# A two-block transformer kernel: chunk-by-chunk hand-over between GEMM stages, reordered at eight stage boundaries

### Which function is being tuned?

```python
def first_block(x, p, ...):                       # layer a, then layer b
    h = mixer_a(x, ...)  or  mixer_b(x, ...)      # in-projection, attention, (o * silu(gate)) @ w_o
    x = layer_norm(ALPHA * x + h, ln_g[i], ln_b[i])
    x = x + (p[i] @ w_ple[i]) * sigmoid(x @ w_ple_gate[i])

def second_block(x, c, ...):
    mod = silu(c) @ w_mod + b_mod                 # six rows: shift, scale, gate for each half
    h = rmsnorm(x, pre_mix_g) * (1 + scale_a) + shift_a
    proj = h @ w_in                               # latent attention and two recurrent scans on its parts
    mix = concat([attn_out, rec_out]) @ w_out
    x = x + gate_a * rmsnorm(mix, post_mix_g)
    h = rmsnorm(x, pre_mlp_g) * (1 + scale_m) + shift_m
    y = square(relu(h @ w_up)) @ w_down
    x = x + gate_m * rmsnorm(y, post_mlp_g)
```

### What was edited?

It has eight parts.
1. `STAGES`: four modulation tiles go from a_idx (its third and fourth unit) to a_out.
2. PE's `arriving`: the transposes of chunk c+1 stand in the middle of the quarter that multiplies chunk c (a new parameter `middle` of `quarter`), so the first product comes directly after the first chunk's transposes.
3. ACT and DVE get a common helper `arriving` for the seams with four chunks: normalise chunk c, then the columns; DVE's low parts of the third and the fourth quarter stand behind chunks 0 and 3.
4. `norm_and_embed`: DVE makes the next stage's first two low parts ahead of the last addition, and none between variance and reciprocal; ACT makes the third high part ahead of the root.
5. The ple stages and the two gates: the last Sigmoid or Silu stands ahead of the next stage's third high part; in ple0 and ple1 the embedding's last small product stands ahead of the last quarter. In layer b some of the softplus work moves behind the gate's stage.
6. Mixer to mlp: `mix_gain` multiplies the mixer's output by `x_pg` in chunks ahead of the statistics (chunks 0 and 1 behind addition 5, chunk 2 behind addition 6, chunk 3 behind the statistics). After the reciprocal, eight instructions (output times 1/std plus residual) stand where there were eight multiplications and four additions. ACT's squares wait for each half chunk.
7. mlp's first two low parts: the first goes between additions 6 and 7, the second ahead of the wait for the squares.
8. The memset of the MLP's sum goes; its first use copies in place of adding.

The diff, with unchanged lines left out:

```diff
@@ -65,8 +65,8 @@
 STAGES = [
-    ("a_idx", 4, (0, 0, 2, 2), 4, 276), ("a_qkv", 6, (2, 2, 2, 2, 2, 2), 4, 512), ("a_gate", 4, (2, 2, 2, 2), 4, 512),
-    ("a_out", 4, (0, 0, 0, 2), 4, 512), ("ple0", 4, (0, 2, 2, 2), 4, 512),
+    ("a_idx", 4, (0, 0, 0, 0), 4, 276), ("a_qkv", 6, (2, 2, 2, 2, 2, 2), 4, 512), ("a_gate", 4, (2, 2, 2, 2), 4, 512),
+    ("a_out", 4, (0, 2, 2, 2), 4, 512), ("ple0", 4, (0, 2, 2, 2), 4, 512),
     ("b_kvq", 6, (0, 3, 3, 3, 2, 2), 4, 512), ("b_gate", 4, (2, 2, 2, 2), 4, 512), ("b_out", 4, (0, 2, 2, 2), 4, 512),
@@ -936,7 +936,8 @@
-    gemm("a_gate", keep(m.pa, 3072, ACT.Silu), late=1, aside=a_scores_aside)
+    gemm("a_gate", keep(m.pa, 3072, ACT.Silu), late=2, aside=a_scores_aside)
+    high_unit("a_out", 0, [2])
@@ -968,24 +969,28 @@
     def norm_and_embed(name_out, name_ple, layer):
-        gemm(name_out, nothing, late=2)
+        gemm(name_out, nothing, late=1)
         std(layer + 1)
-        high_unit(name_ple, 0, [2])
-        high_columns(0, 6)
-        high_unit(name_ple, 0, [3])
-        high_columns(12, 2)
+        arriving(name_ple)
...
-        gemm(name_ple, gate, late=1)
+        gemm(name_ple, gate, late=2)
+    def arriving(name):
+        high_columns(0, 4)
+        high_unit(name, 0, [3])
+        high_columns(8, 4)
     norm_and_embed("a_out", "ple0", 0)
-    high_columns(0, 6)
+    high_columns(0, 2)
+    high_unit("b_kvq", 0, [2])
+    high_columns(4, 2)
     high_unit("b_kvq", 0, [3])
-    high_columns(12, 2)
+    high_columns(8, 4)
     gemm("b_kvq", keep(m.pb, 0))
@@ -1028,7 +1033,7 @@
             logs((0, 1))
-        if b == 13:
+        if b == 14:
             logs((2, 3))
@@ -1036,7 +1041,8 @@
-    gemm("b_gate", keep(m.pb, 3072, ACT.Silu), late=1, aside=softplus_aside)
+    gemm("b_gate", keep(m.pb, 3072, ACT.Silu), late=2, aside=softplus_aside)
+    high_unit("b_out", 0, [2])
     weights(0)
@@ -1048,10 +1054,9 @@
+    high_unit("c_f", 0, [2])
     std(3)
-    high_columns(0, 6)
-    high_unit("c_f", 0, [3])
-    high_columns(12, 2)
+    arriving("c_f")
     act.wait_ge(m.s_res_stored, 16)
@@ -1249,20 +1254,15 @@
     act.activation(m.x_sc[:], m.x_sc[:], ACT.Identity, bias=1.0).then_inc(m.s_x_scale, 1)
+    high_unit("mlp", 0, [0, 1])
     std(5)
+    high_unit("mlp", 0, [2])
     for c in range(4):
-        act.wait_ge(m.s_x_added, c + 1)
         for rb in range(RB):
+            act.wait_ge(m.s_x_added, 2 * c + rb + 1)
             act.activation(m.mix[:, rb, 512 * c:512 * c + 512], m.res[:, rb, 512 * c:512 * c + 512], ACT.Square, accum_out=m.x_sq[:, rb, c:c + 1]).then_inc(m.s_x_sq, 1)
-        if c < 2:
-            high_unit("mlp", 0, [c])
     std(6)
-    high_unit("mlp", 0, [2])
-    high_columns(0, 6)
-    high_unit("mlp", 0, [3])
-    high_columns(12, 2)
+    arriving("mlp")
     mlp = PLAN["mlp"]
@@ -1424,6 +1424,15 @@
+    def arriving(normalise, following):
+        for c in range(4):
+            normalise(c)
+            if c in (0, 3):
+                low_unit(following, 0, [3 if c else 2])
+            low_columns(4 * c, 2)
@@ -1510,7 +1519,8 @@
-    gemm("a_gate", late=1, aside=a_scores_aside)
+    gemm("a_gate", late=2, aside=a_scores_aside)
+    low_unit("a_out", 0, [2])
@@ -1561,14 +1571,14 @@
-        gemm(name_out, add, late=4)
+        gemm(name_out, add, late=2)
         lane.sync()
...
         dve.tensor_scalar(m.msq[:, 0:RB], m.mv[:, 0:RB, 1], LN_EPS, None, ALU.add).then_inc(m.s_var_ready, 1)
-        low_unit(name_ple, 0, [0])
         dve.wait_ge(m.s_rows_landed, 32 * (layer + 1))
         inverse_std(layer + 1)
-        for c in range(4):
+        def layer_normed(c):
             x = [m.res[:, rb, chunk(c)] for rb in range(RB)]
@@ -1576,15 +1586,14 @@
                 lane.n["y"] += 1
-            if c < 2:
-                low_unit(name_ple, 0, [c + 1])
-            low_columns(4 * c, 2)
-            if c == 2:
-                low_unit(name_ple, 0, [3])
+        arriving(layer_normed, name_ple)
         dve.wait_ge(m.s_y_ready, lane.n["y"])
...
             u, s = 2 * i + k, st.s0 // 2 + i
+            if (layer, u) == (0, 3):
+                low_columns(0, 2)
             product_done(st, i, k)
@@ -1606,12 +1615,13 @@
-        gemm(name_ple, embed, late=1)
+        gemm(name_ple, embed, late=2)
     norm_and_embed("a_out", "ple0", 0)
-    low_columns(0, 6)
+    low_unit("b_kvq", 0, [2])
+    low_columns(4, 2)
     low_unit("b_kvq", 0, [3])
-    low_columns(12, 2)
+    low_columns(8, 4)
     gemm("b_kvq")
@@ -1661,11 +1671,12 @@
             magnitudes(3)
-        if b >= 14:
-            softplus(b - 12)
-    gemm("b_gate", late=1, aside=softplus_aside)
+    gemm("b_gate", late=2, aside=softplus_aside)
     less_later(0)
+    softplus(2)
+    softplus(3)
+    low_unit("b_out", 0, [2])
     less_later(1)
@@ -1681,27 +1692,24 @@
-    def normed(x, gain, shift, out, following, left):
-        for c in range(4):
+    def normed(x, gain, shift, out, following):
+        def scaled(c):
             for rb in range(RB):
...
             lane.n["y"] += 1
-            if c < left:
-                low_unit(following, 0, [c + 1])
-            low_columns(4 * c, 2)
-            if c == 2:
-                low_unit(following, 0, [3])
+        arriving(scaled, following)
...
     inverse_std(3)
-    normed(m.res, m.c_g1, m.c_sh, m.c_h, "c_f", 0)
+    normed(m.res, m.c_g1, m.c_sh, m.c_h, "c_f")
@@ -1953,26 +1961,33 @@
     low(om, 1, [3])
-    for b in range(5, 8):
-        add_mix(b)
-    def into_residual(y, gain, done):
-        for c in range(4):
-            for rb in range(RB):
-                lane.did(stt(y[:, rb, chunk(c)], y[:, rb, chunk(c)], m.rstd[:, rb:rb + 1], gain[:, chunk(c)], ALU.mult, ALU.mult))
-            lane.sync()
-            ins = dve.tensor_tensor(m.res[:, :, chunk(c)], m.res[:, :, chunk(c)], y[:, :, chunk(c)], ALU.add)
-            ins.then_inc(done, 1)
+    add_mix(5)
+    def mix_gain(c):
+        x = m.mix[:, :, chunk(c)]
+        lane.did(dve.tensor_tensor(x, x, m.x_pg[:, chunk(c)].unsqueeze(1).broadcast_to((P, RB, 512)), ALU.mult))
+    dve.wait_ge(m.s_x_gains, 1)
+    lane.sync()
+    mix_gain(0)
+    mix_gain(1)
+    add_mix(6)
+    lane.sync()
+    mix_gain(2)
+    low_unit("mlp", 0, [0])
+    add_mix(7)
     lane.sync()
...
     mean_square()
+    mix_gain(3)
     dve.wait_ge(m.s_res2_landed, 16)
     inverse_std(5)
-    dve.wait_ge(m.s_x_gains, 1)
-    into_residual(m.mix, m.x_pg, m.s_x_added)
-    low_unit("mlp", 0, [0])
+    lane.sync()
+    for c in range(4):
+        for rb in range(RB):
+            x = m.res[:, rb, chunk(c)]
+            stt(x, m.mix[:, rb, chunk(c)], m.rstd[:, rb:rb + 1], x, ALU.mult, ALU.add).then_inc(m.s_x_added, 1)
+    low_unit("mlp", 0, [1])
@@ -1981,10 +1996,9 @@
     dve.wait_ge(m.s_rows2_landed, 64)
-    normed(m.res, m.x_g1, m.x_sh, m.mix, "mlp", 2)
-    lane.link(dve.memset(m.y[:], 0.0))
+    normed(m.res, m.x_g1, m.x_sh, m.mix, "mlp")
@@ -2020,7 +2034,9 @@
                 y = m.y[:, :, chunk(k - 4)]
-                dve.tensor_tensor(y, y, m.g[:, 2 * (k % 2):2 * (k % 2) + 2, :], ALU.add).then_inc(m.s_g_free[k % 2], 1)
+                products = m.g[:, 2 * (k % 2):2 * (k % 2) + 2, :]
+                ins = dve.tensor_tensor(y, y, products, ALU.add) if q else dve.tensor_copy(y, products)
+                ins.then_inc(m.s_g_free[k % 2], 1)
                 if last:
@@ -2046,10 +2062,12 @@
-    def quarter(st, u, j, pair, x0, first, last, xh=m.xh, xl=m.xl):
+    def quarter(st, u, j, pair, x0, first, last, xh=m.xh, xl=m.xl, middle=None):
...
         for kk in range(st.kq):
+            if middle and kk == st.kq // 2:
+                middle()
             for rb in range(RB):
@@ -2118,20 +2136,18 @@
-            def product(j):
-                for b in range(2):
-                    pe.wait_ge(m.s_t_free[b], (n + 2 * j + 2 + 1 - b) // 2 + 1)
-                quarter(st, 0, j, 0, 4 * j, j == 0, j == 3)
-            for c in range(4):
+            def arrive(c):
...
                     blocks(bank_for_columns(), lambda kt, rb: x[:, rb, T * q + P * kt:T * q + P * kt + P])
-                if c:
-                    product(c - 1)
-            product(3)
+            arrive(0)
+            for c in range(4):
+                for b in range(2):
+                    pe.wait_ge(m.s_t_free[b], (n + 2 * c + 2 + 1 - b) // 2 + 1)
+                quarter(st, 0, c, 0, 4 * c, c == 0, c == 3, middle=(lambda: arrive(c + 1)) if c < 3 else None)
             lane.n["y"] += y_total
@@ -2299,7 +2315,15 @@
-        gemm(name_ple, embed, arriving(m.res, 8, 2))
+        def embed_first(u):
+            if u == 0:
+                embed(0)
+        def embed_aside(b):
+            if b in (7, 11, 14):
+                embed(b // 4)
+        gemm(name_ple, embed_first, arriving(m.res, 8, 2), embed_aside)
```

### What does the profiler show before the change?

How to read it: one execution, slowest core, us unless ns; L and a number is a source line. 1 busy time by engine, 2 the same in 40 slices (tenths; PEclk the granted TensorE clock), 3 DMA queues, 4 the chain that set the end, 5 groups by cost and what they waited for, 6 DMA issues and landing times.

```text
span 2335.7 us, 24553 instructions
## 1 busy us (share of the span) xinstructions
PE 2201.6 (94%) x10387; PEld 1834.3 (79%) x10387; DVE 1445.4 (62%) x1382; ACT 1014.6 (43%) x991; POOL 24.5 (1%) x39
## 2 busy tenths in 40 slices
PE   8999989799999998897999998995999999999997
PEld 8778878677888677776878988884888888888886
DVE  6768655655765756676876676458544544644555
ACT  5443653333345733332444555543443443443432
POOL 0000000000000000000000000010000000000000
PEclk9999999899999999898999999997999999999999
DMA  8867628465986537466962333463755755755753
GB/s 323 326 225 277 236 100 310 162 219 182 332 301 245 198 127 310 164 269 228 367 247 99 119 111 138 144 270 100 260 183 195 259 191 193 257 185 194 268 182 126
DMA packets 73693, 503.58 MB, mean 216 GB/s; under 512 B 8752, under 2 KB 9328, under 8 KB 16240
## 3 DMA queue, kind: packets, MB, share of 16 engines
q1 hardware_dynamic: 73296, 501.92, 59.4%
q10 hardware_dynamic: 288, 0.10, 0.0%
HBM read 497.74 MB, written 4.24 MB: 215 GB/s over the span
## 4 chain that ended last, share of the span: by engine, by line
PE 86%; DVE 6%; ACT 4%; DMA 2%; issue 1%; SPq 0%; POOL 0%; DVEq 0%; POOLq 0%; ACTq 0%
PE products L2058 66%; PE products L2480 9%; ACT w_high L808 2%; PE transposed L2102 2%; DVE w_low L1322 2%; PE aside L2298 1%; PE transposed L2409 1%; DMA raw<-in_w_a_idx 1%; DVE raw L1336 1%; PE transposed L2145 1%; DMA raw<-in_w_c_f 1%; PE aside L2145 1%; PE products L2351 0%; DVE residual L1577 0%; DVE residual L1574 0%
## 5 line engine op out<-in xcount | busy, mean ns | idle before, releaser
L1322 DVE TENSOR_TENSOR w_low<-raw,w_high 128x2048 fp32r<-128x2048 f32 (+3 forms) x360 | 799.5, 2223 | 686.0 <-ACT w_high L808 685.4
L808 ACT ACTIVATE w_high<-raw 128x2048 fp32r<-128x2048 f32 (+3 forms) x360 | 669.1, 1859 | 964.6 <-PE products L2058 854.8
L2058 PE MATMUL products<-w_high,x_high 128*128 128x512 f32 (+2 forms) x2032 | 792.1, 390 | 18.0 <-DVE w_low L1322 13.2
L2058 PE MATMUL products<-w_low,x_high 128*128 128x512 f32 (+2 forms) x2032 | 783.0, 385 | 0.0
L2058 PE MATMUL products<-w_high,x_low 128*128 128x512 f32 (+2 forms) x2032 | 782.7, 385 | 0.0
L2058 PEld LDWEIGHTS products<-w_high,x_high 128*128 128x128 f32 x2032 | 387.0, 190 | 92.9 <-issue 20.7
L2058 PEld LDWEIGHTS products<-w_high,x_low 128*128 128x128 f32 x2032 | 385.9, 190 | 74.7
L2058 PEld LDWEIGHTS products<-w_low,x_high 128*128 128x128 f32 x2032 | 386.4, 190 | 73.5 <-issue 1.4
L1336 DVE SCALAR_TENSOR_TENSOR raw<-raw,cond_row 128x2048 f32<-128x2048 f32 x96 | 219.3, 2284 | 2.8 <-DMA raw<-in_w_mod 2.8
L2058 PE MATMUL products<-w_high,u_high 128*128 128x512 f32 x512 | 200.0, 391 | 0.0
L2058 PE MATMUL products<-w_high,u_low 128*128 128x512 f32 x512 | 199.3, 389 | 0.0
(11 more groups left out here) (378 smaller groups left out, 1507.7 us busy)
## 6 DMA issues: line engine op xcount, KB each, us to landing
raw<-in_w_mlp SPq DMA_DIRECT2D x128, 1024.0 KB, 4.9
raw<-in_w_mod SPq DMA_DIRECT2D x96, 1024.0 KB, 5.0
raw<-in_w_ple SPq DMA_DIRECT2D x32, 1024.0 KB, 5.6
raw<-in_w_a_qkv SPq DMA_DIRECT2D x24, 1024.0 KB, 6.1
raw<-in_w_b_kvq SPq DMA_DIRECT2D x24, 1024.0 KB, 5.8
raw<-in_w_a_gate SPq DMA_DIRECT2D x16, 1024.0 KB, 5.9
raw<-in_w_a_out SPq DMA_DIRECT2D x16, 1024.0 KB, 6.5
raw<-in_w_b_gate SPq DMA_DIRECT2D x16, 1024.0 KB, 5.6
```

What stands on the lines that cost most here:

```text
L808: act.activation(m.hi[:, slot(st, u, j), 0:n], m.raw[:, RAW_SLOT[at], 0:n], ACT.Copy).then_inc(m.s_w_high, 1)
L1322: dve.tensor_tensor(m.lo[:, r, 0:n], m.raw[:, RAW_SLOT[at], 0:n], m.hi[:, r, 0:n].bitcast(F32), ALU.subtract).then_inc(m.s_raw_used, 1)
L2058: ins = pe.matmul(bank, x[:, x0 + kk, a], wt[(slice(None),) + w], start=first and kk == 0 and n == 0, stop=last and kk == st.kq - 1 and n ...
```

### How fast was the old version?

| what | value |
|---|---|
| median of 3 runs | 2335.7 us (2335.06 to 2338.01) |
| profiled execution | 2337.45 us, of which the span is 2335.7 us |
| mean granted TensorE clock | 0.971 |
| PE / DVE / ACT / POOL busy | 2201.6 / 1445.4 / 1014.6 / 24.5 us |
| chain of work that ended last | PE 86%, DVE 6%, ACT 4%, DMA 2% |

### What was expected?

PE, busy 94% of the span, was taken as the bound, leaving its idle time and slow matmuls at seams to win. Eight terms sum to 42.0 us off the profiled 2337.45, giving 2295.5, stated as 2295; range 2286 to 2307.

### Faster or slower?

Change in run time: -1.6%.

The changed kernel takes 2299.15 us (median, 2298.47 to 2299.30) against 2335.66 before: 36.5 less, ratio 0.9841 with a 95% interval of 0.9824 to 0.9858. The forecast was 2295, that is 41 less than the median, with a range of 2286 to 2307. The profiled execution took 2299.21, with a span of 2297.4, so the two spans lie 38.3 apart.

What follows compares the result with a forecast made beforehand.

Steps and rivals of the forecast that it cites:

- Seams as the place of the gain: Seams between stages: PE waits there, then its matmuls run for a while at a lower clock; five seams gain 1.75 to 10.2.
- rivals 3 and 4: PE stops in the middle of every quarter: 2342, chance 0.02; saved time all taken by a later wait: 2337, chance 0.02.
- The layer norms: Seams into ple0 and ple1: earlier transposes and first product, then 25.4 to the unit's end; 10.2 us less each.
- I take 1.2: Unit behind a seam's wait: the lower clock costs 1.2 us on top of 24.2 without waits, giving 25.4.
- c_f and mlp: Seams ple1 into c_f and mixer into mlp: units end earlier, by 6.6 us (5 to 7.5) and 7.1 (5.5 to 10.1).
- POOL's block: Mixer into mlp: the first scaling is blocked by POOL's two-SBUF-input product until 1572.3; without the block the seam gains 10.1.
- Rival 1: Mixer into mlp: POOL blocks nothing or is done earlier, so 45 us less in all, 2292; chance 0.12.
- a_idx, the gates and b_kvq: Smaller terms: a_idx into a_qkv 3.5 us less, a_gate 1.1, b_gate 1.5, ple0 into b_kvq 1.75.
- a_out pays nothing for its tiles: a_out: the four moved modulation loads cost nothing, as b_out already carries this pattern inside an unbroken 81.63 us.
- Rival 2: Behind the seams, later weight loads give part back at c_f, b_kvq, a_idx and elsewhere: 28 us less, 2309; chance 0.10.

Runs made afterwards that it cites:

- pool_halves: The changed kernel with POOL's second gain product in two halves, each started with the product that DVE's additions 6 and 7 take from PSUM: 2295.86 us, ratio 0.9830.

### Why was the prediction right, and where its terms were off?

- *Seams as the place of the gain.* Right: nearly all of it lies in the named windows. No wait took the place of the removed ones, and rivals 3 and 4 didn't happen: PE never stops in the middle of a quarter for more than a moment, since DVE's chunk comes in time. The sum is nearer to the result than its terms are: those of the two norms and of c_f were 5.0 too large, those of a_idx, the gates and b_kvq 2.8 too small, and 1.65 went in a stretch that no term names.
- *The layer norms* (8.3 and 7.7 for 10.2). The steps to the first product held to a tenth. What was mis-sized is the unit: it took 27.3 and 27.6 from first product to end, not 25.4. Of this 0.55 is the unit at full speed, 24.75 where I had 24.2, since eight transposes in its middle take 1.0 and not 0.8. The rest is "I take 1.2" for what the clock costs behind the wait; it cost 2.6 and 2.9. I had read 1.2 from the first quarter of ple0, which ran after PE had already worked and waited a second time, and from the third of c_f, behind another wait of 2.00; with the new order the products are the first long work behind the wait. That the wait makes the stretch slow is shown by the matmuls put into it. Its size varies between executions of the same instructions: in pool_halves ple0's unit took 26.1, so there it cost 1.4.
- *c_f and mlp* (6.0 for 6.6, 7.1 for 7.1): the same error, only smaller (units of 26.2 and 26.4), and first products 0.2 and 1.0 earlier than the sum had them. At mlp the two errors cancel; that its term came out is luck.
- *POOL's block*: right in place and size (3.46 on the first scaling, 5.82 - 2.36, and 2.97 at the transposes against 3.05). Rival 1 is thereby out. It ate almost the whole effect of scaling in advance: the transposes come 0.82 earlier than before, 3.8 with the block gone.
- *a_idx, the gates and b_kvq*: each 0.8 to 0.9 under what the traces show, b_gate 0.3, and a_out pays nothing for its tiles, as argued from b_out. b_kvq was not tried by itself, so what the moved small product alone is worth stays open; of its 2.6, some 1.5 hangs on the clock staying up behind the wait of 2.10, which it did not do in pool_halves.
- *What was tried and what was only read.* PE's order, the root, b_gate's part and the tiles were each tried (9.2, 2.1, 1.8 and 2.3 by the medians, some 15 of the 36.5). The rest is read from the traces: the stop ahead of the fourth chunk, a_gate, b_kvq, and what the new order of DVE brings at the mixer without POOL's block.
- *Rival 2* (given back at c_f): PE waits 1.18 for c_f's loads behind the seam, 1.48 before. Nothing was given back there.

### What carries over to other kernels?

A wait on the matmul engine is to be priced with the slow stretch behind it: here each of four waits cost the unit behind it another 1.4 to 2.9 in the executions profiled. A first product that starts earlier is not all gain: 17.4 of earlier starts were worth 9.2 here, since other work moved in behind the start and part of what moved up ran at half speed. Where the wait itself can't go, unread matmuls in it can bring as much as a reordering (10.0 here for a few lines, against 9.2 and 10.2 for PE's order). And before a two-input DVE instruction is moved to an idle place, look at what POOL does there.

### What did the runs show that I had not expected?

- In ple0 the clock came back 8.89 after the first transposes in the changed kernel (433.12 to 442.01), with products behind them, but 6.34 after them in pool_halves, with the same instructions (433.89 to 440.23), and 10.06 after them with the old order (434.63 to 444.69).
- Behind the same wait of 2.6 the clock fell in some executions and not in others, 1.65 us apart; stretches like this are likely part of the kernel's scatter, which I didn't test.
